# Chunk 0's decay of a gated DeltaNet scan, computed within the gated MLP's stage

**Profiler page.** The page is one execution under the profiler, slowest core; times in us unless marked ns, Lnnn a source line. Parts: engine busy times, 40 slices in busy tenths (PEclk is TensorE's granted clock), DMA queues, the critical chain, the costliest instruction groups (busy, mean ns, idle before and its releaser), DMA issues.

```text
span 1588.6 us, 35201 instructions; the slowest of 8 cores (1578.3 to 1588.6 us)
## 1 busy us (share of the span) xinstructions
PE 1329.2 (84%) x13172; PEld 823.8 (52%) x13172; DVE 859.5 (54%) x1517; ACT 715.3 (45%) x1460; POOL 471.1 (30%) x576
## 2 busy tenths in 40 slices
PE   4776699988689978699978769999887999759998
PEld 3444233556478867344444433345636788644443
DVE  1367388144646656335553768934473656552456
ACT  2467596454234443222234779936523544322220
POOL 1134101133466674200001340003336676630000
PEclk9899799989889999799999979999997999879999
DMA  9900843821000000745506007044200000053552
GB/s 185 185 22 12 106 55 44 107 28 14 14 3 16 17 2 15 120 64 70 80 1 118 20 14 89 1 58 66 28 1 15 8 11 16 16 84 63 80 80 106
DMA packets 83029, 80.73 MB, mean 51 GB/s; under 512 B 7856, under 2 KB 75440, under 8 KB 82864
## 3 DMA queue, kind: packets, MB, share of 16 engines
q0 software_dynamic: 62656, 58.04, 27.1%
q1 hardware_dynamic: 20208, 20.45, 4.4%
HBM read 125.76 MB, written 10.75 MB: 86 GB/s over the span
## 4 chain that ended last, share of the span: by engine, by line
PE 56%; DVE 16%; issue 8%; DMA 8%; ACT 7%; POOL 5%; DVEq 0%; SPq 0%; ACTq 0%; POOLq 0%
PE pp L805 8%; PE pp L449 4%; PE pp L800 4%; DVE scr L1339 4%; DVE arena L1159 4%; PE pp L715 4%; PE pp L709 3%; PE pp L578 3%; PE pp L815 3%; DMA wr<-w_in 3%; DMA x<-xin 2%; DMA wm<-w_mod 2%; PE ps L805 2%; PE pp L621 2%; DVE arena L1167 2%
## 5 line engine op out<-in xcount | busy, mean ns | idle before, releaser
L987 ACT ACTIVATE arena<-pp 128x1024 bf16<-128x1024 f32 x160 | 152.6, 1021 | 27.5 <-PE pp L531 27.0
L805 PE MATMUL pp<-hT,wr 128*128 128x512 bf16 x616 | 148.9, 385 | 3.7 <-DMA wr<-w_in 3.7
L1159 DVE TENSOR_TENSOR arena<-pp,arena 128x512 f32<-128x512 f32 (+2 forms) x125 | 81.7, 654 | 125.0 <-ACT arena L1137 120.6
L1644 POOL DMA_DIRECT2D wr<-w_in x32 | 28.3, 886 | 353.6 <-PE pp L800 90.2
L1339 DVE RECIPROCAL scr<-ps 64x512 f32<-64x512 f32 x32 | 107.4, 3355 | 32.4 <-PE ps L551 29.8
L1137 ACT ACTIVATE arena<-pp 128x512 f32<-128x512 f32 x77 | 46.0, 597 | 149.1 <-PE pp L805 149.0
L531 PE MATMUL pp<-arena 100*128 100x512 bf16 x320 | 99.2, 393 | 14.6 <-DVE brT L1159 6.9
L805 PEld LDWEIGHTS pp<-hT,wr 128*128 128x128 bf16 x616 | 60.7, 99 | 79.5 <-issue 8.8
L551 PE MATMUL ps<-arena 128*128 128x512 bf16 x320 | 97.8, 388 | 0.7 <-ACT arena L987 0.7
L1170 DVE TENSOR_REDUCE arena<-scr 128x8 f32<-128x768 f32 (+2 forms) x68 | 50.4, 741 | 71.7 <-ACT scr L1022 66.4
L1159 DVE TENSOR_TENSOR arena<-arena 128x512 f32<-128x512 f32 (+4 forms) x166 | 81.2, 508 | 7.5 <-DVE arena L1159 0.3
(11 more groups left out here) (351 smaller groups left out, 3100.4 us busy)
## 6 DMA issues: line engine op xcount, KB each, us to landing
wr<-w_in POOLq DMA_DIRECT2D x28, 1024.0 KB, 14.0
wm<-w_mod POOLq DMA_DIRECT2D x16, 512.0 KB, 7.1
wr<-w_br POOLq DMA_DIRECT2D x6, 1024.0 KB, 11.3
wr<-w_mod POOLq DMA_DIRECT2D x4, 1024.0 KB, 27.4
x<-xin SPq DMA_DIRECT2D x8, 512.0 KB, 28.7
wr<-w_o POOLq DMA_DIRECT2D x4, 1024.0 KB, 12.2
y<-x SPq DMA_DIRECT2D x8, 512.0 KB, 2.6
nckv<-arena SPq DMA_DIRECT2D x16, 128.0 KB, 1.7
```

The lines of the kernel that those rows point to most:

```text
L805: x = pe.matmul(out=gl[:], lhsT=wgp[:, kc, (oc_ % 4) * 128:(oc_ % 4 + 1) * 128], rhs=hT[:, kc, hf * 512:(hf + 1) * 512], start=(kc == 0), ...
L987: act.activation(out=PT[idx % 3], in_=SP2.tile("S", l, idx)[:], func=AF.Exp, scale=SC).then_inc(*act_attn.up(("PT", l, idx)))
L1159: return dve.tensor_tensor(out=out, in0=in0, in1=in1, op=op)
```

**Starting point.**

| what | us |
|---|---|
| time, median of 3 runs (lowest) | 1588.44 (1586.79) |
| the profiled execution's own time | 1590.54 |
| its span, slowest core (core 6) | 1588.6 |
| spans of all cores | 1578.3 to 1588.6 |
| granted TensorE clock, by core | 0.931 to 0.941 |
| busy: TensorE, VectorE, ScalarE, GpSimd | 1329.2, 859.5, 715.3, 471.1 |
| first layer, window 380 to 424 (MLP): TensorE, VectorE, ScalarE, GpSimd busy; clock | 36.9, 28.5, 13.1, 12.5; 0.94 |
| first layer, window 424 to 465 (first two rounds of the scan), the same | 29.7, 12.9, 14.4, 25.1; 0.78 |
| first layer, window 465 to 488 (third round), the same | 21.0, 14.5, 11.0, 15.0; 1.00 |

**Reference program.**

```python
def _gdn_chunk(q, k, v, g, beta, s0):
    ...
    gc = jnp.cumsum(blk(g), axis=-1)
    ...
    diff = gc[..., :, None] - gc[..., None, :]
    decay = jnp.where(incl, jnp.exp(jnp.where(incl, diff, 0.0)), 0.0)
    A = jnp.where(strict, jnp.einsum('nbhid,nbhjd->nbhij', kb, kc) * decay, 0.0)
    Tinv = lax.linalg.triangular_solve(A + eye, ...)       # the inverse
    ...
    def step(S, xs):                                       # the scan, chunk after chunk
        v_new = ui - wi @ S
        att = jnp.einsum('bhid,bhjd->bhij', qi, ki) * di
        o = (qi * jnp.exp(gi)[..., None]) @ S + att @ v_new
        ...

def _chunk_mlp(u, v, p):
    u = jax.nn.gelu(u)
    vf = jax.nn.gelu(v).astype(jnp.float32)
    vn = (layer norm of vf over the channels)
    sv = jnp.einsum('gpq,bnqgc->bnpgc', p['w_s'], vr) + ...
    return u * sv.reshape(B, T, CM_WIDTH)
```

**Change tried.** Chunk 0's decay, in both directions, is no longer a round of the scan: the scan's loop starts one round later, and each engine's MLP program steps through `g_decay` for chunk 0 at fixed tiles. On TensorE the sums stand ahead of the first projection of tile 1 and the mask's matmul ahead of its second, the query-key products ahead of tile 3, the key-key products ahead of tile 4; on ScalarE all exponentials stand between tiles 0 and 1; on VectorE the two products of each direction stand in ticks 3 and 4; on GpSimd the scaled queries and keys follow tiles 2 and 3, the masking tiles 5 and 7. The buffers of the scan are allotted in another order, so that chunk 0's decay finds memory that the MLP does not use. A wait is added ahead of ScalarE's first copy of an inverse, for GpSimd's zeroing of its target.

```diff
--- before.py
+++ after.py
@@ -284,8 +284,8 @@
 
 
 
-        parts0 = [Region(x, 4096) for x in (scr[:].bitcast(BF16), scr2[:].bitcast(BF16), wm[:].rearrange("p a b -> p (a b)"))]
-        parts0.append(Region(arena, TOP, after_b))
+        parts0 = [Region(scr[:].bitcast(BF16), 4096), Region(wm[:].rearrange("p a b -> p (a b)"), 4096),
+                  Region(arena, TOP, after_b), Region(scr2[:].bitcast(BF16), 4096)]
         parts1 = [Region(wring[i][:], 8192) for i in range(4)]
 
         def room(d, dt=F32, late=False, cols=128):
@@ -298,13 +298,18 @@
         row = Region(rowp[:].bitcast(BF16), 8000)
         Ebc, Dk = both(), both()
         qg, kg, attT, Sbb, kp, Rb = ([None] * n for n in (3, 3, 3, 2, 2, 2))
+        Mf = both()
+        Pm, N0 = [both(cols=64)], [both(cols=64)]
+        N1 = both(cols=64)
+        for a in (qg, kg, attT):
+            a[0] = both(BF16)
+        for a in (Pm, N0):
+            a.append(both(cols=64))
+        HG = both(cols=64)
+        for a in (kp, Rb):
+            a[0] = both(BF16)
         for a in (qg, kg, attT):
             a[2] = both(BF16)
-        Mf = both()
-        Pm, N0 = ([both(cols=64) for _ in range(2)] for _ in range(2))
-        N1, HG = both(cols=64), both(cols=64)
-        for a in (qg, kg, attT, kp, Rb):
-            a[0] = both(BF16)
 
         Sa, Sc = both(late=True), both(late=True)
         xv, Sbb[0], Sbb[1], qg[1], kg[1] = ([room(0, BF16), row.buf([4, 128], BF16)] for _ in range(5))
@@ -358,6 +363,11 @@
 
         def wland(l, name):
             return (d_wkv[name[1]] if name[0] == "wkv" else d_w[WT[name][0]]).at("w", l, name)
+
+        def step(parts, n):
+            for _ in range(n):
+                for p in parts:
+                    next(p, False)
 
         def cd(s_, d):
             return s_ if d == 0 else 7 - s_
@@ -612,9 +622,14 @@
 
             def c_mlp(l):
                 wcu, wcv = wview("cu"), wview("cv")
+                first = [g_decay(l, 0, d) for d in range(2)]
                 for t in range(8 + 3):
+                    if t in (3, 4):
+                        step(first, 4 if t == 3 else 3)
                     if t < 8:
                         for name, wc in (("cu", wcu), ("cv", wcv)):
+                            if t == 1:
+                                step(first, 1)
                             ps = bank(MM, (name, l, t), act_c, (name, l, t))
                             w.wait_ge(*wland(l, name))
                             for kc in range(8):
@@ -779,7 +794,7 @@
                 yield True
 
             def gdn(l):
-                for s_ in range(-2, 9):
+                for s_ in range(-1, 9):
                     parts = [g_scan(l, s_, d) for d in range(2) if 0 <= s_ < 8]
                     parts += [g_inverse(l, s_ + 1, d) for d in range(2) if 0 <= s_ + 1 < 8]
                     parts += [g_decay(l, s_ + 2, d) for d in range(2) if s_ + 2 < 8]
@@ -1022,7 +1037,11 @@
                     act.activation(out=qsq[t % 2], in_=q32[t % 3], func=AF.Square).then_inc(*act_b.up(("sq", l, t)))
 
             def c_mlp(l):
+                first = [g_decay(l, 0, d) for d in range(2)]
                 for tb in range(8):
+                    if tb == 1:
+                        w.wait_ge(*dve_b.at("ss", l, 15))
+                        step(first, 3)
                     w.wait_ge(*pe_c.at("cu", l, tb))
                     if tb >= 4:
                         w.wait_ge(*dve_c.at("oc", l, tb - 4))
@@ -1079,6 +1098,8 @@
                     yield True
                 yield True
                 w.wait_ge(*pe_gdn.at(*("PHP",) + k))
+                if s_ == 0:
+                    w.wait_ge(*pool_gdn.at("Rz", l))
                 if s_ >= 2:
                     w.wait_ge(*pe_gdn.at("U", l, s_ - 2, d))
                 act.copy(out=R[T, :, :], in_=v4(BB[d])[T, :, :]).then_inc(*act_gdn.up(("R",) + k))
@@ -1399,7 +1420,10 @@
             def c_mlp(l):
                 cb0 = l * NCOL
                 bs = colp[:, cb0 + C_BS:cb0 + C_BS + 4]
+                first = [g_decay(l, 0, d) for d in range(2)]
                 for t in range(8 + 4):
+                    if t in (3, 4):
+                        step(first, 6 if t == 3 else 2)
                     tb = t - 3
                     if 0 <= tb < 8:
                         w.wait_ge(*pe_c.at("sv", l, tb))
@@ -1743,8 +1767,8 @@
                 w.wait_ge(*dve_c.at("brC", l, 7))
                 for d in range(2):
                     for i in range(2):
-                        pool.memset(ap=Rb[i][d], constant=0.0)
-                for s_ in range(-2, 9):
+                        pool.memset(ap=Rb[i][d], constant=0.0).then_inc(*pool_gdn.up(("Rz", l)))
+                for s_ in range(-1, 9):
                     if s_ == 7:
                         w.wait_ge(*pe_gdn.at("O", l, 6, 1))
                         load(l, ("br", 0))
@@ -1775,6 +1800,12 @@
                     pool.tensor_scalar(out=st_[:, 10:11], in0=st_[:, 9:10], scalar1=EPS, scalar2=None, op0=ALU.add).then_inc(*pool_c.up())
                     w.wait_ge(*pool_c.now())
                     pool.tensor_tensor(out=st_[:, 11:12], in0=st_[:, 10:11], in1=mhalf[:, 0:1], op=ALU.pow).then_inc(*pool_c.up(("rs", l, t)))
+                    if t in (2, 3):
+                        step(first[t - 2:t - 1], 1)
+                    if t in (5, 7):
+                        w.wait_ge(*dve_gdn.at("tot", l))
+                        w.wait_ge(*pool_c.now())
+                        step(first[t // 2 - 2:t // 2 - 1], 1)
 
             def load_half(l, k, before):
                 if before is not None:
```

**Outcome.** Change in run time: -0.99%.

The kernel with the change took 1572.93 us (median of 4 runs, 1571.46 to 1575.9) beside 1588.44 us for the kernel before on the same chip (median of 1586.79, 1588.44 and 1591.97): ratio 0.9901, 95% interval 0.9885 to 0.9917. The spans of the profiled execution are 1559.7 to 1571.0 us; the slowest core is core 7.

The account below looks back on a forecast made before the run. Where the change acts, a chain crossing engines was taken to bound the kernel, not a busy engine. Per layer 14.5 - 6 - 1.3 = 7.2 us, 14.4 us in two, gave 1574 us, between 1563 and 1587.

Parts of the forecast that it names:

- the stretch behind the MLP: From chunk 0's sums to chunk 1's, 16.7 us; all but two 1.1 us transposes goes, freeing 14.5 us a layer.
- the MLP's growth: Within the gated MLP, which takes over chunk 0's decay: estimated 6 us longer a layer.
- ScalarE's hold: Ahead of the second tile's gelu: table loads and exponentials, 6.1 us, making that tile's gate input 4 to 5 us late.
- VectorE's four products: Within the MLP: four added products of 0.69 us, 2.8 us, part hidden where VectorE waits for the late second tile.
- GpSimd's share fits into its gaps: Within the MLP: GpSimd's part of chunk 0's decay fits its gaps, with no time added in the sum.
- The way to the slower side: ScalarE's hold idles TensorE, its clock falls, six tiles' projections take twice as long: some 20 us a layer, near 1614 us.
- loading the exp table anew: At the scan's start, after the MLP: the load lies on the chain again and costs 1.3 us a layer.
- the later rounds stay as they were: Scan rounds after chunk 0's overlap decay, inverse and scan; the change leaves them as they were.

**Why the sum was right, and two of its terms were not.**

The main cause of the measured gain is that chunk 0's decay no longer runs alone behind the MLP. From the end of the MLP to chunk 1's sums it took 16.5 us a layer, and it takes 1.5 us now; the MLP pays for that with 8.5 us in the first layer and 7.0 us in the second. With the round behind that 1.3 and 0.6 us shorter, 7.9 and 8.5 us a layer remain (all are medians of the cores), and the kernel went from 1588.44 to 1572.93 us. Two runs show that the move is the cause: with the new layout of the buffers alone the stages stayed at 81.9 and 81.3 us (before: 81.8 and 81.3 us), and with GpSimd's masking alone put back behind the MLP the kernel took 1582.53 us beside 1584.85 us for the kernel before on that chip, a ratio of 0.9985.

Point by point:

- The prediction read the stretch behind the MLP as a chain that crosses engines with nothing beside it, and took 14.5 us a layer off the path: 16.7 us less two transposes of 1.1 us. Measured are 15.0 us. This step held.
- It priced the MLP's growth at 6 us a layer. This step failed in size: 8.5 and 7.0 us. Its first part held: ScalarE's hold (two table loads, two exponentials and eight short ones, 6.1 us by the prediction's sum and 6.3 us in the trace) makes the second tile's gate input late by 4.25 us, where 4 to 5 were forecast. With exp in the place of gelu in the MLP, which spares the two table loads, the growth was 5.6 us.
- Of VectorE's four products, 2.8 us, a part was to hide behind the late tile. It did: cut to one column, they gave back 1.1 us in the first layer and 1.2 us in the second, about one of the two pairs.
- "GpSimd's share fits into its gaps" was wrong. It fits GpSimd's own time, but the masking reads memory while VectorE normalizes the last tile, and the two operations of that tile take 0.93 and 1.50 us instead of 0.74 and 0.75 us. With the masking put behind the MLP they took 0.74 and 0.75 us, and the MLP was 0.9 us shorter. The Trainium skill, page "SBUF — State Buffer", section "SBUF: two separate sides", says that a VectorE operation with two inputs in SBUF and a GpSimd operation that reads SBUF exclude one another for the length of the instruction. The trace agrees in kind: VectorE's 1.50 us operation, started at 423.86 beside a GpSimd operation that ran from 423.28 to 424.80, ended 0.56 us behind it. That is less than the 0.75 us that the operation takes alone, so some 0.2 us of it, by this difference, did run beside the other, and there the measurement decides.
- The way to the slower side that the prediction named, TensorE's clock falling within the MLP, was real but small. In the first layer the fourth tile's projections took up to 5.30 us instead of 3.62 us, at a granted clock of 0.76 over that stretch (7 us, cores 0 and 7), and the tile came 1.7 us later than where the clock held. In the second layer five of the eight cores were spared, and their MLP took 48.5 to 48.7 us for 50.2 us on the other three: that is the difference between 7.0 and 8.5 us. With the shorter hold, without the table loads, all cores were spared in both layers. The clock was back at 1.00 over the tiles that followed (14 us on core 7), not lost for the six tiles that the prediction feared for.
- Added up for the first layer: about 4.1 us for ScalarE's hold with TensorE's sums, 2.3 us for the slow clock and TensorE's other matmuls, 1.2 us for VectorE's later products, 0.9 us for the masking, 8.5 us in all. The first three are steps in the lateness of the gate inputs from tile to tile (4.1 us at the third tile, 6.4 at the fourth, 7.6 at the sixth and the eighth), so their split is read from the trace; the products and the masking were also measured by taking them away. The parts are not independent, since a shorter hold also kept the clock up.
- It added 1.3 us a layer for loading the exp table anew at the scan's start, and held that the later rounds stay as they were. This step failed: the round from chunk 1's sums to chunk 2's, which now holds the load, became shorter by 1.3 and 0.6 us. The load itself costs about 0.5 us there: where chunk 1's 16 sum matmuls took 2.3 to 2.5 us, the round took 22.1 to 22.3 us with the load and 21.6 to 21.8 us with exp in the place of gelu in the MLP, so that nothing is loaded. The same edit of the kernel before shortened the stretch behind the MLP by 0.3 us only (16.19 for 16.52 us), since the load runs while TensorE is still at the second direction's sums.
- What shortens the round is TensorE's clock, as far as the traces show, and the prediction had no term for it. Before, TensorE was busy for 4.6 of the 13 us ahead of chunk 1's sums (first layer, core 6), and in 15 of 16 stretches (eight cores, two layers) the granted clock over the first 3.6 us of the round was 0.50, the sums took 3.62 us and the round 23.2 to 23.8 us. With the change the MLP's last matmuls lead straight into the round: that clock was 0.74 to 0.91, the sums took 2.3 to 2.9 us and the round 22.1 to 22.6 us. With the masking put back behind the MLP, the three stretches with sums of 3.62 us had rounds of 23.5 to 23.6 us, and the 13 others, with sums of 2.9 to 3.2 us, 22.6 us. No run changed the clock alone.

So that the time came out at 1572.93 us for a forecast of 1574 us is in part luck: an MLP priced 1 to 2.5 us a layer too low was met by a table load priced 0.8 us too high and by a faster clock in the round behind, which the prediction did not foresee.

The trace of the changed kernel bears on another figure: the Trainium skill, page "ScalarE: Activation LUTs", section "What ACT_TABLE_LOAD costs", gives about 1283 ns for a load and about 1380 ns more for a drain. The load took 1.28 us here, as stated. The drain is not seen: the exponentials end at 388.30, the load starts at 388.31 and the gelu behind it at 389.61, so a change of table costs 1.3 us on ScalarE in this kernel, and the measurement decides.

**What to carry to other kernels.**

A round that holds one small dependent chain alone is worth moving into a stage that leaves its engines idle at times, but that stage is a chain too: price the move by how late its next tile becomes, not by the idle share of its engines. Here ScalarE was busy for 13 of 44 us in the receiving stage, and a hold of 6.3 us still came through as 4.25 us. Move the chain as a whole: with its last link, GpSimd's masking, left behind, nearly all of the gain was gone.

**What was not expected of the hardware.**

The same wait of 2.07 us on TensorE was followed by a granted clock of 0.76 over the next 7 us in one layer and 1.00 in the other, on the same core in the same execution, so a stage can take two lengths (49.97 or 48.49 us for the MLP on that core) without any change in the program. What decides between the two is not shown. A table load did not run ahead of the wait of the instruction that needs it: at 383.27 of the profile after it starts only once TensorE's sums are there, though ScalarE had been free for 0.24 us, and before the change it had stood idle for 10.94 us ahead of the load at 426.88.
